# Eight transposes of the residual in one group, and the row of scales by transposes

## The chip, the cores and the metric

The kernel runs on one core of a Trainium2 chip. The metric is the device time of the whole program in microseconds, the median of several runs. Engines are named as the profile names them: PE is TensorE, PEld its weight loads, DVE is VectorE, ACT is ScalarE, POOL is GpSimd, SP is SyncE.

## What is computed

256 tokens of width 1024 pass through two blocks, all in fp32. The first is a layer of its own, the second has four layers. Each layer is a mixer and an FFN around a residual x. Cut to what matters here:

```python
def first_block(x, ...):
    x = x + 0.5 * _swiglu(_rmsnorm(x, n1_g), ffn1_w_in, ffn1_w_out)
    h = _rmsnorm(x, n2_g)
    ...                                   # two attention mixers on h @ w_in
    x = x + merged @ w_out
    x = x + 0.5 * _swiglu(_rmsnorm(x, n3_g), ffn2_w_in, ffn2_w_out)
    return _rmsnorm(x, nf_g)

def second_block(h, ...):
    for i in range(4):                    # stick-breaking, conv, GLA, stick-breaking
        m = mixer_i(rms_norm(h, gains[i, 0]))
        h = h + rms_norm(m, gains[i, 1])
        f = jnp.square(jax.nn.relu(rms_norm(h, gains[i, 2]) @ w_up)) @ w_down
        h = h + rms_norm(f, gains[i, 3])
    return h
```

## The kernel before

Every product of an activation and a weight matrix is made of three matmuls on rounded halves (`split_mm`, lines 2081 to 2087): high times high, high times low, low times high. ACT makes the high half of each weight part (`split_hi`, line 682 or 677), DVE the low half (`split_lo`, line 1263 or 1260). The order of work is written out by hand for each engine, as one list of stages that every engine walks through: "gated" and "squared" (FFNs), "lin" (input projections, with the mixer's small matmuls woven in), "out" (output projections), and "bound", the boundary between two of them where x is updated.

At a boundary x (`x`, two token tiles of 128 by 1024, held with tokens on the partitions) gets the result of the stage before added by DVE in two halves of 512 columns (lines 1314, 1318 or 1323, semaphore `x_half`). It is then turned, so that the next stage finds the model width on the partitions: `turn_half(s, t, half)` (line 2313) waits for that half of token tile t and issues four 128 by 128 transposes into one PSUM bank. ACT copies the bank to `xhi` (`turned_hi`, line 819), DVE subtracts for `xlo` (`turned_lo_half`, line 1297), and the first matmuls of the next stage wait for `xlo` of half 0 at k = 0 and of half 1 at k = 4 (`turned`). The norm's scale is applied later, when results leave PSUM, so the turn does not wait for it.

There are eleven boundaries with a turn. The four transposes of a half are placed between matmuls that are there anyway:

- token tile 0, in the last matmuls of the stage before, once its own accumulation is over. In the five output projections this is the last of four accumulations (`(t, c) == (1, 1)`), at k = 2 and 4, or 4 and 6 after the stick-breaking mixer (lines 2510, 2664, 2747, 2913). In the FFNs it is `after_tile1` in the tail of the down projection, at the places 2 and 3 (first gated FFN), 4 and 5 (second gated FFN, whose boundary also holds the final norm of the first block) or 4 and 6 (squared FFNs) of `x_at` (lines 2278 to 2289). The first boundary has no stage before it and turns both halves of tile 0 at once.
- token tile 1, in the second job of the next stage (`first_jobs`, `turns_tile1`), at k = 4 and 6, for every stage.

In a squared FFN most of the hidden layer is computed with the hidden units on the partitions, and so the scales of the 256 tokens are needed as a row that is the same on all partitions. `rows_of_scales` (line 2151) makes it: for each token tile, a matmul of a column of scales, broadcast to 128 by 128, with the identity. ACT copies it from PSUM (line 757). There are four squared FFNs. The same trick with 16 partitions stands in `gla_low` (line 2778).

Of the kernel before, what the change touches and what calls it, by code (L numbers as in the profile page):

```python
# [15 lines left out]
P = 128  # L16
# [252 lines left out]
def build(nc, x_in, w_parts, gains, first_in, const_in, suffix_in, bias_line, conv_w, gla_low, gla_up, gla_b, out):  # L269
    STAGES, TOTAL = stage_list()  # L270

    with ExitStack() as ctx:
# [25 lines left out]
        stat = sb("stat", [P, 10, 6])  # L298
# [13 lines left out]
        RS, NEG_RS = 7, 8  # L312
# [1758 lines left out]
        def _(pe):  # L2071
# [41 lines left out]
            def first_jobs(s, bank_of, parts_of):  # L2113

                turn = s["turns_here"]

                def tile0(k):
                    if k % 4 == 0:
                        turned(s, 0, k // 4)

                def tile1(k):
                    if k % 4 == 0:
                        turned(s, 1, k // 4)

                def turns_tile1(k):
                    if k in (4, 6):
                        turn_half(turn, 1, k // 2 - 2)

                if turn["add"] is None:
                    for half in range(2):  # L2130
                        turn_half(turn, 0, half)
                    keep_clock(6, 9)
                counted_job(0, bank_of(0, 0), parts_of(0), tile0)
                counted_job(0, bank_of(1, 0), parts_of(1), turns_tile1)
                counted_job(1, bank_of(0, 1), parts_of(0), tile1)
                counted_job(1, bank_of(1, 1), parts_of(1))

            def ffn(s, gated):
# [12 lines left out]
                def rows_of_scales():  # L2151

                    pe.wait_ge(norm_ready, s["norms"])
                    for t in range(NT):
                        ins = nc.tensor.matmul(ps[:, 3, t * P:(t + 1) * P],
                                               stat[:, RS, ROW_NORM + t:ROW_NORM + t + 1].to_broadcast([P, P]), ident,
                                               start=True, stop=True)
                    ins.then_inc(row_ps, 1)

                def up_turned(i, j, u):  # L2160
# [114 lines left out]

                places = [(i, j, kk) for i in tail for j in range(downs) for kk in range(2)]
                turn_at = {places[1]: 0, places[3]: 1}
                x_at = {}
                if nxt is not None:
                    low, high = (4, 5) if nxt["final"] else (2, 3) if gated else (4, 6)  # L2280
                    x_at = {places[low]: 0, places[high]: 1}

                def after_tile0(i, j, kk):
                    if not kind_turned and (i, j, kk) in turn_at:
                        turn_hidden(iters - 1, turn_at[i, j, kk])

                def after_tile1(i, j, kk):
                    if (i, j, kk) in x_at:
                        turn_half(nxt, 0, x_at[i, j, kk])

                down_tile(0, tail, after_tile0)
                down_tile(1, tail, after_tile1)
# [169 lines left out]
            def ab_tail(s, mix, out):  # L2462

                n0, turn, nxt = out["n_part"], s["then"], out["turn_next"]

                def rows_a(t, ks):
                    for k in ks:
                        n = s["n_part"] + k // 2
                        if k == 0:
                            pe.wait_ge(lin_evac, mix["n_lin"])  # L2470
                            if t == 1:
                                pe.wait_ge(o_lo_ready, 8)
                        if t == 0:
                            weights(n)
                            pe.wait_ge(o_lo_ready, k + 1)
                        for c in range(2):
                            ins = split_mm(ps[:, 4 + 2 * t + c, :], OHI[:, k, t * P:(t + 1) * P], OLO[:, k, t * P:(t + 1) * P],
                                           n, 2 * (k % 2) + c, k == 0, k == 3)
                        if k == 3:
                            ins.then_inc(br_ready, 1)  # L2480
                        elif (t, k) == (1, 1):
                            ins.then_inc(w_used, 1)

                def rows_b(t, ks):
                    for k in ks:
                        n = s["n_part"] + 2 + k // 2
                        if k == 0:
                            pe.wait_ge(biased, 8)
                            pe.wait_ge(pt_ready, 8)
                        if t == 0:  # L2490
                            weights(n)
                            pe.wait_ge(o_lo_ready, k + 5)
                        for c in range(2):
                            ins = split_mm(ps[:, 2 * t + c, :], OHI[:, k + 4, t * P:(t + 1) * P], OLO[:, k + 4, t * P:(t + 1) * P],
                                           n, 2 * (k % 2) + c, k == 0, k == 3)
                        if k == 3:
                            ins.then_inc(br_tile, 1)
                        elif (t, k) == (1, 1):
                            ins.then_inc(w_used, 1)

                def rows(t, c, ks):
                    for k in ks:
                        n = n0 + 2 * c + k // 4
                        if t == 0 and k % 4 == 0:
                            weights(n)
                        if c == 0 and k % 4 == 0:
                            turned(out, t, k // 4)
                        if c == 1 and k == 0:
                            turned(out, t, 1)
                        if (t, c) == (1, 1) and k in (2, 4):  # L2510
                            turn_half(nxt, 0, k // 2 - 1)
                        ins = split_mm(ps[:, 2 * t + c, :], xhi[:, k, t * P:(t + 1) * P], xlo[:, k, t * P:(t + 1) * P],
                                       n, k % 4, k == 0, k == KT - 1)
                        if t == 1 and k == 3:
                            ins.then_inc(w_used, 1)
                        if k == KT - 1:
                            ins.then_inc(acc_ready, 1)

                ab_weights_turn(6)
                ab_values(mix, 5)  # L2520
                rows_a(0, range(0, 3))
                ab_weights_turn(7)
                ab_values(mix, 6)
                rows_a(0, [3])
                rows_b(0, [0])
                ab_values(mix, 7)
                rows_b(0, range(1, 4))
                rows_a(1, [0, 1])
                turn_half(turn, 0, 0)
                rows_a(1, [2])  # L2530
                rows_b(1, [0])
                rows_a(1, [3])
                rows(0, 0, [0])
                turn_half(turn, 0, 1)
                rows(0, 0, [1])
                rows_b(1, [1])
                rows(0, 0, [2, 3])
                rows_b(1, [2])
                rows(0, 0, [4])
                rows_b(1, [3])  # L2540
                rows(0, 0, range(5, 8))
                rows(0, 1, [0])
                turn_half(turn, 1, 0)
                rows(0, 1, range(1, 8))
                turn_half(turn, 1, 1)
                rows(1, 0, range(0, 8))
                rows(1, 1, range(0, 8))
# [105 lines left out]
            def sb_out(s, mix):  # L2653
# [3 lines left out]
                def rows(t, c, ks):  # L2657
                    for k in ks:
                        n = n0 + 2 * c + k // 4
                        if t == 0 and k % 4 == 0:  # L2660
                            weights(n)
                        if (t, c) == (0, 0) and k % 2 == 0:
                            pe.wait_ge(xlo_ready, 4 * mix["n_xt"] + k // 2 + 1)
                        if (t, c) == (1, 1) and k in (4, 6):
                            turn_half(nxt, 0, k // 2 - 2)
                        ins = split_mm(ps[:, 2 * t + c, :], xhi[:, k, t * P:(t + 1) * P], xlo[:, k, t * P:(t + 1) * P],
                                       n, k % 4, k == 0, k == KT - 1)
                        if t == 1 and k == 3:
                            ins.then_inc(w_used, 1)
                        if k == KT - 1:  # L2670
                            ins.then_inc(acc_ready, 1)
# [64 lines left out]
            def conv_out(s, mix):  # L2736
# [3 lines left out]
                def rows(t, c, ks):  # L2740
                    for k in ks:
# [2 lines left out]
                            weights(n)  # L2744
                        if (t, c) == (0, 0) and k % 2 == 0:
                            pe.wait_ge(xlo_ready, 4 * mix["n_xt"] + k // 2 + 1)
                        if (t, c) == (1, 1) and k in (2, 4):
                            turn_half(nxt, 0, k // 2 - 1)
                        ins = split_mm(ps[:, 2 * t + c, :], xhi[:, k, t * P:(t + 1) * P], xlo[:, k, t * P:(t + 1) * P],
                                       n, k % 4, k == 0, k == KT - 1)  # L2750
                        if t == 1 and k == 3:
# [148 lines left out]
            def gla_out(s, mix):  # L2900
# [3 lines left out]
                def rows(t, c, ks):  # L2904
                    for k in ks:
# [4 lines left out]
                            turned(s, t, k // 4)  # L2910
                        if (t, c) == (0, 1) and k == 4:
                            turned(s, 0, 1)
                        if (t, c) == (1, 1) and k in (2, 4):
                            turn_half(nxt, 0, k // 2 - 1)
                        ins = split_mm(ps[:, 2 * t + c, :], xhi[:, k, t * P:(t + 1) * P], xlo[:, k, t * P:(t + 1) * P],
                                       n, k % 4, k == 0, k == KT - 1)
                        if t == 1 and k == 3:
# [112 lines left out]
```

## Time and profile before

| | |
|---|---|
| median of 3 runs | 1747.32 us (1746.93 to 1747.36) |
| the profiled execution, whole time | 1747.31 us |
| its span, first to last instruction | 1745.2 us |
| PE busy | 1731.1 us (99%) |
| PEld busy | 1428.5 us (82%) |
| DVE busy | 1182.1 us (68%) |
| ACT busy | 1040.5 us (60%) |
| POOL busy | 142.9 us (8%) |
| DMA | 310.38 MB, mean 178 GB/s |

The busy time of PE counts every matmul from its start to its modelled end, and neighbouring matmuls overlap: a matmul of 512 columns is listed with 0.39 us and its successor starts 0.23 us later. What a group of instructions takes of the time is therefore read from starts, or from the chain that ended last, which counts each piece from the release of the one before. Rows of the timeline merge neighbouring instructions of one line into one, with their number behind the x. The chain's rows are merged in the same way, and its starts lie a little later than the timeline's (it counts ends).

### The profile page before, as it was taken

What the parts mean: (1) busy time and instruction counts of PE and PEld (TensorE: products, weight loads), DVE (VectorE), ACT (ScalarE), POOL (GpSimd) and SP (SyncE); (2) the same over time, 40 slices, a digit from 0 to 9 for tenths busy, and PEclk for the clock granted to TensorE, in tenths of its full rate; (3) what the DMA queues carried; (4) which work ended last, traced back from release to release, by engine and by line L of the source; (5) the groups of instructions that cost most, each with busy time, mean ns of one, the idle gap of its engine ahead of it and who ended that gap; (6) DMA issues with size and microseconds to landing.
All of it is one profiled execution on the core that took longest, in us unless ns stands there. A gap on an engine that the chain in (4) does not pass through costs nothing.

```text
span 1745.2 us, 22576 instructions
## 1 busy us (share of the span) xinstructions
PE 1731.1 (99%) x8589; PEld 1428.5 (82%) x8589; DVE 1182.1 (68%) x1674; ACT 1040.5 (60%) x1650; POOL 142.9 (8%) x121
## 2 busy tenths in 40 slices
PE   8999999999999999999999999999999999999998
PEld 7888887788888877888888888888888888778887
DVE  6756567777666777766577766587776657777664
ACT  7755567757565766644475644477664447666542
POOL 0000010200000010211000111002021100102110
PEclk9999999999999999999999999999999999999999
DMA  8545454255554533555544555453455555335551
GB/s 317 202 183 193 156 206 145 97 193 183 203 188 155 224 116 126 201 186 184 188 184 169 214 188 188 168 205 146 157 191 187 190 181 194 123 119 211 189 192 73
DMA packets 44907, 310.38 MB, mean 178 GB/s; under 512 B 5232, under 2 KB 5616, under 8 KB 8320
## 3 DMA queue, kind: packets, MB, share of 16 engines
q1 hardware_dynamic: 44384, 307.79, 47.9%
q8 instruction: 68, 1.11, 0.2%
q0 software_dynamic: 272, 1.05, 0.2%
q14 instruction: 39, 0.32, 0.1%
q10 hardware_dynamic: 144, 0.11, 0.0%
HBM read 307.88 MB, written 1.05 MB: 177 GB/s over the span
## 4 chain that ended last, share of the span: by engine, by line
PE 97%; DMA 1%; DVE 1%; ACT 1%; issue 0%; SPq 0%; DVEq 0%; ACTq 0%
PE ps L2085 25%; PE ps L2087 24%; PE ps L2086 24%; PE ps L2174 10%; PE ps L2176 5%; PE ps L2323 1%; DMA raw<-in_w_parts 1%; PE ps L2199 1%; PE ps L2588 1%; PE ps L2574 1%; PE ps L2602 1%; PE ps L2411 0%; PE ps L2560 0%; DVE wlo L1263 0%; PE ps L2590 0%; PE ps L2458 0%
## 5 line engine op out<-in xcount | busy, mean ns | idle before, releaser
L1263 DVE SCALAR_TENSOR_TENSOR wlo<-raw,first,whi 128x512 fp32r<-128x512 f32 x704 | 500.8, 773 | 124.2 <-ACT whi L682 123.6
L682 ACT ACTIVATE whi<-raw,first 128x512 fp32r<-128x512 f32 x704 | 449.6, 713 | 101.4 <-PE ps L2087 81.2
L2085 PE MATMUL ps<-whi,xs 128*128 128x512 f32 x1184 | 477.1, 403 | 1.3 <-DVE wlo L1263 1.2
L2087 PE MATMUL ps<-whi,xs 128*128 128x512 f32 x1184 | 462.6, 391 | 0.0
L2086 PE MATMUL ps<-wlo,xs 128*128 128x512 f32 x1184 | 461.6, 390 | 0.0
L1260 DVE TENSOR_TENSOR wlo<-raw,whi 128x2048 fp32r<-128x2048 f32 x110 | 251.6, 2307 | 69.8 <-ACT whi L677 69.7
L2085 PE MATMUL ps<-whi,hhi 128*128 128x512 f32 x720 | 282.9, 393 | 0.4 <-DVE hlo L1391 0.3
L2087 PE MATMUL ps<-whi,hlo 128*128 128x512 f32 x720 | 280.8, 390 | 0.0
L2086 PE MATMUL ps<-wlo,hhi 128*128 128x512 f32 x720 | 280.5, 390 | 0.0
L2174 PE MATMUL ps<-xs,whi 128*128 128x512 f32 x768 | 273.4, 400 | 0.0
L2085 PEld LDWEIGHTS ps<-whi,xs 128*128 128x128 f32 x1184 | 222.6, 188 | 49.8 <-issue 4.8
L2087 PEld LDWEIGHTS ps<-whi,xs 128*128 128x128 f32 x1184 | 222.3, 188 | 47.9
L2086 PEld LDWEIGHTS ps<-wlo,xs 128*128 128x128 f32 x1184 | 223.0, 188 | 41.1
L677 ACT ACTIVATE whi<-raw 128x2048 fp32r<-128x2048 f32 x110 | 209.5, 1912 | 74.5 <-PE ps L2087 62.2
L2176 PE MATMUL ps<-xs,wlo 128*128 128x256 f32 x768 | 215.7, 281 | 0.0
L2174 PEld LDWEIGHTS ps<-xs,whi 128*128 128x128 f32 x768 | 144.3, 188 | 35.1
L2085 PEld LDWEIGHTS ps<-whi,hhi 128*128 128x128 f32 x720 | 135.2, 188 | 29.2 <-DVE hlo L1391 0.9
L2087 PEld LDWEIGHTS ps<-whi,hlo 128*128 128x128 f32 x720 | 135.2, 188 | 29.2
L2086 PEld LDWEIGHTS ps<-wlo,hhi 128*128 128x128 f32 x720 | 135.3, 188 | 27.0
L2176 PEld LDWEIGHTS ps<-xs,wlo 128*128 128x128 f32 x768 | 145.1, 189 | 0.8
L740 ACT ACTIVATE arena<-ps 128x512 f32<-128x512 f32 x48 | 28.7, 598 | 150.0 <-PE ps L2176 150.0
L1409 DVE TENSOR_TENSOR arena<-ps,arena 128x512 f32<-128x512 f32 x48 | 33.2, 691 | 113.8 <-ACT arena L740 113.8
(233 smaller groups left out, 1321.2 us busy)
## 6 DMA issues: line engine op xcount, KB each, us to landing
raw<-in_w_parts SPq DMA_DIRECT2D x285, 1024.0 KB, 4.8
gain<-in_gains SPq DMA_DIRECT2D x10, 512.0 KB, 6.4
x<-in_x SPq DMA_DIRECT2D x2, 512.0 KB, 6.7
raw<-in_w_parts SPq DMA_DIRECT2D x2, 512.0 KB, 6.3
arena<-in_bias_line POOLq DMA_DIRECT2D x1, 1024.0 KB, 10.7
out<-x SPq DMA_DIRECT2D x4, 256.0 KB, 2.1
const<-in_const_in SPq DMA_DIRECT2D x1, 288.0 KB, 13.3
proj<-in_suffix_in SPq DMA_DIRECT2D x1, 128.0 KB, 13.2
```

Of the source, the lines that this page charges most:

```text
L677: nc.scalar.activation(whi[n % HIS][:], raw[n % LOS][:], ACT.Copy).then_inc(hi_ready, 1)
L682: nc.scalar.activation(whi[n % HIS][:, cols], raw[n % LOS][:, cols], ACT.Copy, scale=gcol[:, COLUMNS[n] + kk:COLUMNS[n] + kk + 1]).then_in ...
L740: nc.scalar.activation(LOWER[u], turned_banks(u, 1), ACT.Copy).then_inc(tcopy_ready, 1)
L1260: nc.vector.tensor_tensor(lo[:], whole[:], hi[:].bitcast(F32), ALU.subtract).then_inc(lo_ready, 1)
L1263: nc.vector.scalar_tensor_tensor(out=lo[:, cols], in0=whole[:, cols], scalar=gcol[:, COLUMNS[n] + kk:COLUMNS[n] + kk + 1], in1=hi[:, cols] ...
L1409: nc.vector.tensor_tensor(LOWER[u], turned_banks(u, 0), LOWER[u], ALU.add).then_inc(tsum_ready, 1)
L2085: nc.tensor.matmul(out_ap, a_hi, wh, start=first, stop=False)
L2086: nc.tensor.matmul(out_ap, a_hi, wl, start=False, stop=False)
L2087: return nc.tensor.matmul(out_ap, a_lo, wh, start=False, stop=last)
L2174: nc.tensor.matmul(ps[:, 4 + m, :], whi[n % HIS][:, cols], xs[:, k, :, :].rearrange("p h n -> p (h n)"), start=(k == 0), stop=False)
L2176: ins = nc.tensor.matmul(ps[:, 4 + m, 0:SEQ], wlo[n % LOS][:, cols], xhi[:, k, :], start=False, stop=(k == KT - 1))
L2199: ins = nc.tensor.transpose(ps[:, hidden_bank(s, i, t), k * P:(k + 1) * P], H[i % 2][:, t, k * P:(k + 1) * P], ident)
```

## The change

In every place where half 0 and half 1 of a token tile were turned by two groups of four transposes with matmuls between them, both are now turned one behind the other, as a group of eight. Each half keeps its own wait, its own PSUM bank and its own semaphore increment. In the output projections the group stands at k = 3 (k = 5 after the stick-breaking mixer), in the FFN tails and in the first jobs where half 0 stood. The row of scales is written by `nc.tensor.transpose` of the broadcast column in place of `nc.tensor.matmul` with the identity.

```diff
                 def turns_tile1(k):
-                    if k in (4, 6):
-                        turn_half(turn, 1, k // 2 - 2)
+                    if k == 4:
+                        for half in range(2):
+                            turn_half(turn, 1, half)
...
                     for t in range(NT):
-                        ins = nc.tensor.matmul(ps[:, 3, t * P:(t + 1) * P],
-                                               stat[:, RS, ROW_NORM + t:ROW_NORM + t + 1].to_broadcast([P, P]), ident,
-                                               start=True, stop=True)
+                        ins = nc.tensor.transpose(ps[:, 3, t * P:(t + 1) * P],
+                                                  stat[:, RS, ROW_NORM + t:ROW_NORM + t + 1].to_broadcast([P, P]), ident)
                     ins.then_inc(row_ps, 1)
...
-                x_at = {}
+                x_at = None
                 if nxt is not None:
-                    low, high = (4, 5) if nxt["final"] else (2, 3) if gated else (4, 6)
-                    x_at = {places[low]: 0, places[high]: 1}
+                    low = 4 if nxt["final"] else 2 if gated else 4
+                    x_at = places[low]
...
                 def after_tile1(i, j, kk):
-                    if (i, j, kk) in x_at:
-                        turn_half(nxt, 0, x_at[i, j, kk])
+                    if (i, j, kk) == x_at:
+                        for half in range(2):
+                            turn_half(nxt, 0, half)
...
-                        if (t, c) == (1, 1) and k in (4, 6):
-                            turn_half(nxt, 0, k // 2 - 2)
+                        if (t, c) == (1, 1) and k == 5:
+                            for half in range(2):
+                                turn_half(nxt, 0, half)
```

The last hunk is that of `sb_out`. `ab_tail`, `conv_out` and `gla_out` have the same with `k in (2, 4)` before and `k == 3` after.

## Rows read from the trace of the kernel before

**Rows 1.** The page: TensorE's busy time, its slices and its granted clock.
```profile
PE 1731.1 (99%) x8589; PEld 1428.5 (82%) x8589; DVE 1182.1 (68%) x1674; ACT 1040.5 (60%) x1650; POOL 142.9 (8%) x121
...
PE   8999999999999999999999999999999999999998
...
PEclk9999999999999999999999999999999999999999
```

**Rows 2.** Waits of TensorE: who waited for whom, us in total, times, longest.
```profile
PE ps L2085 <- DVE wlo L1263: 1.2, 3, 0.7
...
PE ps L2085 <- DVE xs L1297: 0.2, 1, 0.2
```

**Rows 3.** The chain that ended last, groups of transposes: start us, us, what.
```profile
249.14 0.87 PE ps L2404 x8
...
392.73 0.44 PE ps L2323 x4
...
713.50 0.44 PE ps L2155 x4
719.59 1.31 PE ps L2199 x12
```

**Rows 4.** The chain from 685 to 687, first and last of eleven rows.
```profile
684.87 0.23 PE ps L2087
...
687.14 0.44 PE ps L2323 x4
```

**Rows 5.** Timeline at the final-norm boundary: start us, us, engine, line, op, out<-in, count.
```profile
569.09 0.39 PE L2087 MATMUL ps<-whi,hlo 128*128 128x512 f32 x1
...
569.32 0.60 PE L2323 MATMUL ps<-first,x 128*128 128x128 f32 x4
...
569.67 0.47 PE L2085 MATMUL ps<-whi,hhi 128*128 128x512 f32 x1
...
569.99 0.39 PE L2086 MATMUL ps<-wlo,hhi 128*128 128x512 f32 x1
...
570.58 0.69 DVE L1297 TENSOR_TENSOR xs<-ps,xs 128x512 fp32r<-128x512 f32 x1 [0.46 <-ACT xs L819]
...
571.46 0.19 PEld L2085 LDWEIGHTS ps<-whi,xs 128*128 128x128 f32 x1
...
571.77 0.60 ACT L819 ACTIVATE xs<-ps 128x512 fp32r<-128x512 f32 x1 [1.22 <-PE ps L2323]
```

**Rows 6.** Timeline of TensorE around a group of eight transposes.
```profile
248.75 0.39 PE L2087 MATMUL ps<-whi,xs 128*128 128x512 f32 x1
248.98 1.03 PE L2404 MATMUL ps<-first,proj 128*128 128x128 f32 x8
...
250.08 0.39 PE L2086 MATMUL ps<-wlo,xs 128*128 128x512 f32 x1
```

**Rows 7.** Timeline, the row of scales.
```profile
713.33 0.61 PE L2155 MATMUL ps<-first,stat 128*128 128x128 f32 x4
```

**Rows 8.** Timelines of the updates of x, final boundary and GLA output.
```profile
566.06 1.42 DVE L1323 SCALAR_TENSOR_TENSOR x<-x,stat,gain 128x512 f32<-128x512 f32 x2
...
1252.44 1.41 DVE L1318 SCALAR_TENSOR_TENSOR x<-arena,stat,x 128x512 f32<-128x512 f32 x2
...
1253.99 0.60 PE L2323 MATMUL ps<-first,x 128*128 128x128 f32 x4
```

**Rows 9.** Timeline at the end of the first stick-breaking output projection.
```profile
686.98 0.60 PE L2323 MATMUL ps<-first,x 128*128 128x128 f32 x4
...
688.43 0.68 DVE L1297 TENSOR_TENSOR xs<-ps,xs 128x512 fp32r<-128x512 f32 x1
...
690.41 0.19 PEld L2085 LDWEIGHTS ps<-whi,xs 128*128 128x128 f32 x1
```

**Rows 10.** Timeline of TensorE at the start of the kernel.
```profile
4.82 1.97 PE L2323 MATMUL ps<-first,x 128*128 128x128 f32 x8 [4.82 <-DMA first<-in_first_in]
...
8.97 0.77 PE L2085 MATMUL ps<-whi,xs 128*128 128x512 f32 x1 [0.26 <-DVE wlo L1263]
```

More of the change, by code:

```diff
@@ L2509, in rows @@
                             turned(out, t, 1)
-                        if (t, c) == (1, 1) and k in (2, 4):
-                            turn_half(nxt, 0, k // 2 - 1)
+                        if (t, c) == (1, 1) and k == 3:
+                            for half in range(2):
+                                turn_half(nxt, 0, half)
                         ins = split_mm(ps[:, 2 * t + c, :], xhi[:, k, t * P:(t + 1) * P], xlo[:, k, t * P:(t + 1) * P],
@@ L2663, in rows @@
                             pe.wait_ge(xlo_ready, 4 * mix["n_xt"] + k // 2 + 1)
-                        if (t, c) == (1, 1) and k in (4, 6):
-                            turn_half(nxt, 0, k // 2 - 2)
+                        if (t, c) == (1, 1) and k == 5:
+                            for half in range(2):
+                                turn_half(nxt, 0, half)
                         ins = split_mm(ps[:, 2 * t + c, :], xhi[:, k, t * P:(t + 1) * P], xlo[:, k, t * P:(t + 1) * P],
@@ L2746, in rows @@
                             pe.wait_ge(xlo_ready, 4 * mix["n_xt"] + k // 2 + 1)
-                        if (t, c) == (1, 1) and k in (2, 4):
-                            turn_half(nxt, 0, k // 2 - 1)
+                        if (t, c) == (1, 1) and k == 3:
+                            for half in range(2):
+                                turn_half(nxt, 0, half)
                         ins = split_mm(ps[:, 2 * t + c, :], xhi[:, k, t * P:(t + 1) * P], xlo[:, k, t * P:(t + 1) * P],
@@ L2912, in rows @@
                             turned(s, 0, 1)
-                        if (t, c) == (1, 1) and k in (2, 4):
-                            turn_half(nxt, 0, k // 2 - 1)
+                        if (t, c) == (1, 1) and k == 3:
+                            for half in range(2):
+                                turn_half(nxt, 0, half)
                         ins = split_mm(ps[:, 2 * t + c, :], xhi[:, k, t * P:(t + 1) * P], xlo[:, k, t * P:(t + 1) * P],
```

## The prediction

> **What bounds the kernel now.** I read the page's list of busy times first. TensorE is busy for 1731.1 of the 1745.2 us, no other engine above 68%, every one of the 40 slices but the first and the last shows a nine for it, and the granted clock shows a nine throughout [rows 1]. A busy engine can still hide short waits, so I read the waits of TensorE next: apart from the first DMA at the start of the kernel [rows 10] nothing there is above 1.2 us, the wait for split weights, and the copies of the turned residual (line 1297) account for 0.2 us, once [rows 2]. So what counts for the time is how long TensorE needs for its own instructions. Something that reaches another engine sooner gives nothing, unless TensorE had been waiting for it; something that reaches another engine later costs only what exceeds the slack ahead of the next wait of TensorE.
>
> The chain that ended last is therefore almost all TensorE, and gives the net time of each group of transposes: four take 0.44 us, eight in a row 0.87, twelve 1.31 [rows 3].
>
> **The merged groups.** Eleven residual boundaries turn x. Ten of them turned token tile 0 in two groups of four (the first boundary had its two together already), and all eleven turned tile 1 so. That makes 21 merges. No transpose is added or taken away: 176 before and after, with the same waits, now issued one behind the other. What can be saved is what a group costs beyond its transposes, the way in and the way out. The timeline shows it. At 569.09 a matmul of 512 columns starts, four transposes start at 569.32, the next matmul is listed at 569.67 and its successor only at 569.99 [rows 5]. From 569.09 to 569.99 is 0.90 us; two matmuls at their usual distance (ten in 2.27 us from 684.87 to 687.14 [rows 4]) would be 0.454. The group costs 0.446. The group of eight at 248.98, by the same reading from 248.75 to 250.08, costs 1.33 less 0.454, 0.876 us [rows 6]. Two fours cost 0.89, an eight 0.875: a merge saves about 0.01 us, and the chain's 0.44 twice against 0.87 says the same. The rows are rounded to 0.01, so I bound it by 0 and 0.02. 21 merges give 0.2 us, between 0 and 0.4. The early start of the matmul behind a group (569.67) is not a gain that is paid twice: the instruction is listed with 0.47 instead of 0.39 and its successor stands where it would have stood.
>
> **The row of scales.** At four places (one in each squared FFN) two calls of a full fp32 matmul broadcast the scales. The two calls of one place are listed as four instructions at 713.33, so a call runs as two [rows 7]. The chain gives the four 0.44 us [rows 3]. Transposes of this form run as one instruction per call (a group of four calls is listed x4 [rows 5]), at 0.109 us each. Two of them then cost 0.22, and each place saves 0.22. Four places: 0.88 us. The bounds: 0 if a transpose of a broadcast column is also issued as two (no transpose in the trace has a broadcast source; the matmul at 713.33 read the same broadcast column without any delay), and 1.3 if the instructions were twice as fast again. I take 0.88, because all transposes in the trace, whatever their source, stand at 0.109.
>
> The Trainium skill, TensorE: Matmul & The Clock Gate, in its table of terms, says that the transpose mode is four times faster for FP32. The rows support a factor of two, 0.22 us a call against 0.109 [rows 3]. By the page's factor the four places would save 0.33 us each, 1.3 in all, and the result would be 1745.8.
>
> **What moves in time.** In the five output projections the two groups sat two steps of k apart and now share the step between them. Half 0 is turned three matmuls (0.68 us) later, half 1 a little earlier. In the three kinds of FFN tail both stand where half 0 stood, and half 1 comes six or twelve matmuls, 1.4 or 2.7 us, earlier; so does half 1 of tile 1 in every first job, by 1.4 us. There are two questions.
>
> Does TensorE now wait for x? The tightest place is 1253.99: DVE's two updates of x run from 1252.44 for 1.41 us, so the second half is there at 1253.85 [rows 8]. It is now needed after the first four transposes have been issued, at a step that itself lies 0.68 us later. Counted only to the start of the group, at 1254.67, the slack is 0.8 us. At the final boundary, where half 1 is turned earlier than before, the two updates run from 566.06 for 1.42 us and are over at 567.48, and the eight transposes start at 569.3 [rows 5, 8]. No wait.
>
> Does the next stage wait for half 0? Its first matmul needs half 0 copied by ACT (0.60) and subtracted by DVE (0.69). At the stick-breaking output the group started at 686.98, DVE worked from 688.43 to 689.12, since it was still busy with weights, and the next stage's first weight load stands at 690.41 [rows 9]. The group now starts at 687.66; its fourth transpose ends 0.60 later, at 688.26, ACT ends at 688.88 and DVE at 689.6. 0.8 us of slack are left. At the boundary with the final norm half 0 does not move, but here the slack is the smallest: DVE ends at 571.27, the weight load of the next stage stands at 571.46 [rows 5]. ACT's copy of half 1 will now run beside that subtraction instead of after it. If the two slowed each other, 0.19 us is what can be lost before TensorE waits. Half 1 is needed only at k = 4 and is now ready earlier than before.
>
> Since ACT's idle time ahead of the second copy goes (1.22 us ahead of 571.77 [rows 5]), its squares and its next splits start about half a microsecond sooner. TensorE was not waiting for them. I cost that at nothing.
>
> **The sum.** The profiled execution took 1747.31 us, 2.11 more than its span of 1745.2; the median of the three runs is 1747.32, so the two bases are the same. 1747.31 - 0.88 - 0.2 = 1746.2 us. That is 0.06% less. About 0.2%, or 3.5 us, is what a measurement of this kernel can tell from no change, and this lies far inside.
>
> **Rivals.**
> The broadcast stays at two instructions, so that this part of the change does nothing. Only the merges are left: 1747.1. For it: no row of a broadcast transpose. Against: the x4 rows of all other transposes.
> A wait takes the place of what was saved. The next stage's first matmul waits for half 0 at the five projections and the final boundary. It decides from the point where the chain of copies is longer by more than 0.8 us (0.19 at the final one). The most that I can find is a whole extra copy ahead of half 0, 0.63 us, which costs 0.45 at the final boundary and nothing at the others: 1746.7. Against: ACT and DVE both work in the order of halves.
> The clock falls: eight transposes in a row make TensorE lose its full clock. At the start of the kernel eight transposes take 1.97 us in place of 1.03 as listed at 248.98, and the matmul at 8.97 is still listed with 0.77 [rows 6, 10]; the granted clock shows a nine there too [rows 1], but by the durations this is the level of 1.2 and not of 2.4 GHz, for some 4.7 us (4.82 to past 8.97). A fall of that length costs 2.35 us. Two of them, less the 1.1 saved, already make 3.6 us; one at each of the 21 places would give 1747.31 - 1.1 + 49.4 = 1795.6. This is the case that ends slower than before, and it decides from two falls on. Against it stand the group of eight at 248.98 and the twelve of 1.31 us, both under a granted clock of nine tenths or more [rows 1, 3, 6].
> The Trainium skill, on the same page in the part on PE-mode transpose, says that transposes do not count as a busy TensorE for the clock. The trace shows no fall behind twelve of them.
> The merges save more than the rows show, for instance the whole 0.08 by which the matmul behind a group is listed longer: 21 times 0.08 is 1.7, and the result 1744.7. Against: the eights and fours in the chain.
>
> **Chances.** Forecast 1746.2: 0.77. Broadcast as before: 0.06. A factor of four in the transposes: 0.03. A wait at the boundaries: 0.07. More from the merges: 0.04. Clock: 0.03. All but the last lie within 0.2% of before; 0.01 of the fifth, were the gain of a merge twice what I can find in a row, would leave it. Faster by over 0.2%: 0.01, within: 0.96, slower: 0.03. The range takes in the cases next to the forecast and the scatter of the runs shown (0.4 us): 1745.2 to 1747.5.
>
> **What will show it.** TensorE's chain should hold groups of eight at 0.87 where it had two of 0.44, and 0.22 at the row of scales, whose line should count eight instructions instead of sixteen. The waits of TensorE should stay at six kinds with line 1297 at 0.2 us. The span should be near 1744.1. Wrong would be: sixteen instructions at the row of scales; a wait for the copies behind 571; matmuls at double distance behind a group of eight; or a time that moves by several us, which would mean that some wait that I count as slack was not.

## The result, and the profile after

The changed kernel takes 1744.86 us (median of 20 runs, 1744.56 to 1745.52) where the kernel before takes 1747.27 (20 runs, 1746.84 to 1747.77). The ratio is 0.9986, with a 95% interval of 0.998 to 0.9992: 2.4 us less. The forecast was 1746.2, 1.1 us less than the execution it started from, with a range down to 1745.2. The change stays within 0.2%, as forecast, but it brings twice what was worked out, and the time lies below the range.

The page of the changed kernel answers to [rows 1], its waits of TensorE to [rows 2]:

```profile
span 1742.7 us, 22560 instructions
...
PE 1728.4 (99%) x8581; PEld 1428.0 (82%) x8581; DVE 1181.8 (68%) x1674; ACT 1039.4 (60%) x1650; POOL 142.2 (8%) x121
...
PEclk9999999999999999999999999999999999999999
```

```profile
PE ps L2085 <- DVE wlo L1263: 1.3, 3, 0.6
...
PE ps L2085 <- DVE xs L1297: 0.2, 1, 0.2
```

The span is 2.5 us shorter. The waits are the same to 0.1 us, the clock is the same, and the instructions of TensorE are fewer by eight, as they should be. So nothing that waited has stopped waiting: the time came out of TensorE's own sequence. The groups are what the forecast said, 0.87 us for the eight at 392.35 against twice 0.44 [rows 3], 0.22 for the row of scales against 0.44. Chain of the changed kernel, groups of transposes (start us, us, what):

```profile
392.35 0.87 PE ps L2324 x8
...
712.92 0.22 PE ps L2156 x2
...
718.70 1.31 PE ps L2199 x12
...
991.85 1.31 PE ps L2199 x12
...
1285.96 1.31 PE ps L2199 x12
...
1585.48 1.31 PE ps L2199 x12
```

The twelve transposes behind the row of scales come four times, once in each layer of the second block, and make good marks. The chain of the kernel before has them here:

```profile
719.59 1.31 PE ps L2199 x12
...
993.29 1.31 PE ps L2199 x12
...
1287.96 1.31 PE ps L2199 x12
...
1588.00 1.31 PE ps L2199 x12
```

The lead of the changed kernel is 0.89, 1.44, 2.00 and 2.52 us. Each layer brings 0.55 us, and a layer holds one row of scales and four merges. By the forecast it should have been 0.22 and 0.04, 0.26. The groups themselves measure as forecast, which points to what follows them. One such place can be read straight from the chains. From the row of scales to the twelve, the kernel before takes 719.59 - 713.50 = 6.09 us [rows 3], the changed one 718.70 - 712.92 = 5.78. That is 0.31 less, of which the row itself explains 0.22: the same 32 matmuls between the two marks run 0.09 us faster, although nothing was done to them.

The two questions about moved work came out as reckoned. Timeline of the changed kernel at the end of the first stick-breaking projection, the place of [rows 9]:

```profile
687.15 1.03 PE L2324 MATMUL ps<-first,x 128*128 128x128 f32 x8
687.78 1.09 ACT L819 ACTIVATE xs<-ps 128x512 fp32r<-128x512 f32 x2 [2.17 <-PE ps L2324]
...
688.41 1.29 DVE L1297 TENSOR_TENSOR xs<-ps,xs 128x512 fp32r<-128x512 f32 x2 [0.41 <-ACT xs L819]
...
689.85 0.19 PEld L2085 LDWEIGHTS ps<-whi,xs 128*128 128x128 f32 x1
```

Both halves of the copy and of the subtraction now run without a gap. DVE ends half 0 near 689.1 and the next stage's first weight load is at 689.85: 0.8 us of slack, as worked out. And no wait for x (lines 1314, 1318, 1323) stands among the waits of TensorE.

### The profile page after: what moved, and what is told of

Read it like the earlier page. It is cut to its first block, busy times and chain, and to the rows that moved or that the text cites. A ratio compares the mean times of both kernels' runs of the same rounds, so it can differ in the third digit from the quotient of the medians.

```text
span 1742.7 us, 22560 instructions
## 1 busy us (share of the span) xinstructions
PE 1728.4 (99%) x8581; PEld 1428.0 (82%) x8581; DVE 1181.8 (68%) x1674; ACT 1039.4 (60%) x1650; POOL 142.2 (8%) x121
## 4 chain that ended last, share of the span: by engine, by line
PE 97%; DMA 1%; DVE 1%; ACT 1%; issue 0%; SPq 0%; DVEq 0%; ACTq 0%
PE ps L2085 25%; PE ps L2087 24%; PE ps L2086 24%; PE ps L2174 10%; PE ps L2176 5%; PE ps L2324 1%; DMA raw<-in_w_parts 1%; PE ps L2199 1%; PE ps L2590 1%; PE ps L2576 1%; PE ps L2604 1%; PE ps L2412 0%; PE ps L2562 0%; DVE wlo L1263 0%; PE ps L2592 0%; PE ps L2459 0%
```

## The experiments

The theory to be tested, formed on the trace above: a group of transposes leaves something behind. The matmuls after it stand a few ns further apart than in steady running, for a limited number of them, and a merge saves one such tail. The rivals: the size of a group was right at 0.01 us and the rest is elsewhere; or the tail exists, but it comes from ACT and DVE, which at that moment read the turned bank and write the operands of the matmuls.

**The merges alone.** The row of scales is put back:

```diff
-                        ins = nc.tensor.transpose(ps[:, 3, t * P:(t + 1) * P],
-                                                  stat[...].to_broadcast([P, P]), ident)
+                        ins = nc.tensor.matmul(ps[:, 3, t * P:(t + 1) * P],
+                                               stat[...].to_broadcast([P, P]), ident, start=True, stop=True)
```

> The 21 merges alone, the row of scales by matmuls as before. The whole change took 2.4 us off, twice what I forecast. Theory (settling): behind every group of transposes the next ten or so matmuls stand a few ns further apart than in steady running (0.235 to 0.228 us instead of 0.2267), so a group costs some 0.05 us beyond its transposes and not 0.01; a merge saves one such tail. Expected: 21 times 0.05, 1.0 to 1.2 us below the kernel before, span near 1744.1. Rival (my forecast was right on the merges and the rest came from the row of scales or from elsewhere): 0.2 us, span near 1745.0. Rival (the difference is scatter between programs): no fixed number, and this run and the next don't add up to 2.5 us.

Measured: 1746.53 us against 1747.27 (ratio 0.9995, 0.9986 to 1.0004), span 1744.3, 0.9 us shorter. The interval of the runs takes in 1, so by themselves they don't tell 0.7 us from nothing. The chain shows more:

```profile
719.22 1.31 PE ps L2200 x12
...
992.77 1.31 PE ps L2200 x12
...
1287.24 1.31 PE ps L2200 x12
...
1587.07 1.31 PE ps L2200 x12
```

The lead over the kernel before is 0.37, 0.52, 0.72 and 0.93. From the first mark to the last there are twelve merges and no row of scales, and the lead grows by 0.56: 0.047 us for a merge. The forecast had 0.01.

**The row of scales alone.** The groups of four as before, the row by transposes.

> The row of scales by transposes alone, the groups of four as before. Settling theory: 0.22 us at each of four places for the two instructions less, and 0.1 to 0.14 more at each because the alternating matmuls behind it run in a shorter rhythm; 1.4 us in all, span near 1743.8. Forecast of the sum: 0.9 us, span 1744.3. With the run of the merges alone the two gains should add up to 2.5 us.

Measured: 1745.85 us (ratio 0.9992, 0.9983 to 1.0), 1.4 less, span 1743.8, 1.4 shorter. The chain at the marks:

```profile
719.22 1.31 PE ps L2198 x12
...
992.57 1.31 PE ps L2198 x12
...
1286.90 1.31 PE ps L2198 x12
...
1586.60 1.31 PE ps L2198 x12
```

A lead of 0.37, 0.72, 1.06 and 1.40: 0.35 us at each place, not 0.22. The two halves of the change add up to 2.3 of the 2.5 us of span. The last 0.2 us is no more than what the start of the kernel scatters: at 39 us, with one merge behind it, the changed kernel is 0.29 ahead of the kernel before, and the next run, in which nothing is changed up to 713 us, is 0.19 ahead there.

**Is it the kind of instruction or the way in?** On the kernel before, each of the two transposes is issued twice:

```diff
-                        ins = nc.tensor.matmul(ps[:, 3, t * P:(t + 1) * P],
-                                               stat[...].to_broadcast([P, P]), ident, start=True, stop=True)
+                        for _ in range(2):
+                            ins = nc.tensor.transpose(ps[:, 3, t * P:(t + 1) * P],
+                                                      stat[...].to_broadcast([P, P]), ident)
```

> As the run with the row alone, but each of the two transposes of the row is issued twice, so four transposes stand where four matmul instructions stood, 0.44 us as before. If the longer rhythm of the alternating matmuls behind the row (0.120/0.240 against 0.117/0.230 in the timeline) is left by the fp32 matmuls, this run has the short rhythm and gains some 0.1 us at each place, 0.4 us in all. If it hangs on how many instructions went before (the phase at which the pipeline is entered), it has the long rhythm and the time of before, 1747.3.

Measured: 1747.35 us (ratio 1.0, 0.9991 to 1.0008), span 1745.2, and the twelve stand at 719.59, 993.28, 1287.94 and 1588.00, within 0.02 us of before. So it is not the fp32 matmuls of the identity that leave the longer rhythm behind them. At this place four instructions, of either kind, lead into the long rhythm, and two transposes into the short one.

**The opposite of the change.** On the kernel before, the eight transposes of a token tile stand in four groups of two, in the first jobs and the output projections (`turn_half` gets the range of transposes it issues):

```diff
-                    if k in (4, 6):
-                        turn_half(turn, 1, k // 2 - 2)
+                    if k >= 4:
+                        turn_pair(turn, 1, k - 4)
```

> The opposite of the change, on the kernel before: in the five output projections and in all eleven first jobs the eight transposes of a token tile stand in four groups of two with three matmuls between them, in place of two groups of four. 32 groups more, no transpose more. Settling theory: each group costs 0.013 us at the way in and out and a tail that the next group cuts short after three matmuls (0.02 us), so 0.03 each and about 1 us above the kernel before. If a group costs only 0.01 us: 0.3 us above, which the span can just show. The copies of half 0 wait for its fourth transpose, 0.7 us later in the first jobs, where nothing is due.

Measured: 1748.04 us (ratio 1.0003, 0.9994 to 1.0012), span 1746.3, 1.1 longer. The size is the expected one, but not for the expected reason. Waits of TensorE and of its weight loads in this run:

```profile
PE ps L2085 <- DVE hlo L1391: 0.8, 2, 0.5
```

```profile
PEld ps L2199 <- DVE arena L1403: 0.5, 2, 0.3
```

The first was 0.3, once, before. The second was not there before: DVE ends its part of the hidden layer (line 1403) at 39.25 and 413.27, 0.6 and 1.1 us later than before, and the transposes of it are held up by 0.2 and 0.3 us. Against this one wait for `wlo` is gone (0.9 in place of 1.2 in total). Some 0.7 us of the 1.1 are therefore waits. The chain says where the rest can be, first and last mark:

```profile
720.59 1.31 PE ps L2199 x12
...
1589.12 1.31 PE ps L2199 x12
```

The lag behind the kernel before is 1.00 at the first mark, with 14 of the 32 groups more ahead of it, and 1.12 at the last. Between the two, where the waits are as before, 18 groups more cost 0.12 us, 0.007 each and not 0.03. That the span grew by 1.1 us, as expected, is luck. The same can be read at each place, from the matmul ahead of a token tile's eight transposes to the fourteenth behind them, less 0.1085 for a transpose and 0.2267 for a matmul. The 21 places cost 0.076 us on average as two groups of four (kernel before), 0.038 as one group of eight (changed kernel), and 0.095 as four groups of two (16 places of this run). So a merge saves one tail, 0.038 (0.043 for the twelve between the marks). Splitting further costs only 0.01 for each group more: the next group comes after three matmuls and leaves no room for the longer tail.

**The cost of a group by itself.** In the two gated FFNs idle transposes stand between matmuls of 512 columns. The bank is one that the following job overwrites, and no engine reads them:

```diff
...
+                def idle_transposes(k):
+                    if k == 0:
+                        for _ in range(next(sizes)):
+                            nc.tensor.transpose(ps[:, 4, 0:P], ident, ident)
...
-                    counted_job(t, up_bank(i, t), place["up", i])
+                    counted_job(t, up_bank(i, t), place["up", i], idle_transposes if t == 0 and i >= 3 else None)
```

> The cost of a group by itself. In the two gated FFNs, sixteen groups of transposes of the identity are put at the start of the job of token tile 0, between matmuls of 512 columns, into the PSUM bank that the job then overwrites. No engine reads them. Sizes 1, 2, 3, 4, 6, 8, 12, 4 in the first FFN and 5, 7, 9, 10, 11, 16, 8, 4 in the second, 120 transposes in all. If the tail comes from TensorE itself, matmuls behind these groups stand at 0.235 to 0.228 for up to ten matmuls as behind the real ones, its length changes with the size, and the span grows by 120 times 0.109 plus 16 times 0.03 to 0.06, 13.6 to 14.0 us. If the tail comes from ACT and DVE, which read the turned bank and write the operands of the matmuls meanwhile, the matmuls behind these groups keep 0.227, and the span grows by 13.1 to 13.3 us.

The sizes add up to 110 transposes, not 120 as the expectation has it. With 110 the two expectations are 12.5 to 12.9 us and 12.0 to 12.2 us. Measured: the span is 1758.0, 12.8 longer; the one time is 1760.07. That is 110 times 0.109 and 16 times 0.05. The timeline of TensorE behind the group of four at 101.87:

```profile
101.64 0.39 PE L2087 MATMUL ps<-whi,hlo 128*128 128x512 f32 x1
101.87 0.60 PE L2149 MATMUL ps<-first 128*128 128x128 f32 x4
102.22 0.47 PE L2085 MATMUL ps<-whi,xs 128*128 128x512 f32 x1
102.53 0.39 PE L2086 MATMUL ps<-wlo,xs 128*128 128x512 f32 x1
102.76 0.40 PE L2087 MATMUL ps<-whi,xs 128*128 128x512 f32 x1
...
105.30 0.39 PE L2086 MATMUL ps<-wlo,xs 128*128 128x512 f32 x1
```

and behind the group of three at 84.73:

```profile
84.73 0.49 PE L2149 MATMUL ps<-first 128*128 128x128 f32 x3
84.98 0.48 PE L2085 MATMUL ps<-whi,xs 128*128 128x512 f32 x1
...
87.34 0.39 PE L2086 MATMUL ps<-wlo,xs 128*128 128x512 f32 x1
```

The matmul at 105.30 is the fourteenth behind the four. With four times 0.109 and thirteen times 0.227 it would stand at 105.26 if there were no tail. The one at 87.34 is the eleventh behind the three: 84.73 and three times 0.109 and ten times 0.227 is 87.33. So the tail is there with no reader at all, and its length changes from group to group. Over the sixteen groups, read as above from the matmul ahead to the fourteenth behind, a group costs 0.02 to 0.064 us beyond its transposes, 0.045 on average. That settles it against the copies of ACT and DVE. Read to the nanosecond, the distances behind the first matmul have an order: nearly all groups run through the end of the same row of distances, 229, 233, 236, 224, 231, 236, 228, 233, 231 ns, and then 227. The groups differ in how far into this row they enter, and that doesn't go by the size: eight transposes entered it once at its start and once further in. The group of sixteen in the same run starts at 517.81 and is 1.66 us ahead of the next matmul (519.47). The matmuls behind keep 0.23 us, and the granted clock of that stretch is 1.00 (the third figure from the end; the last two are the DMA engines' share and GB/s):

```profile
517.00:522.00 5.00, 5.00 (x32) 4.35 (x31) 3.97 (x6) 2.87 (x5) 0.00 (x0) 1.00 0.56 203
```

**More of the same.** The changed kernel, with `gla_low`'s row by transposes and eight pairs of transpose groups in the mixers merged, for instance

```diff
-                if at == (3, 0, 5):
-                    conv_turn(s, 0)
-                elif at == (3, 0, 7):
-                    conv_turn(s, 1)
+                if at == (3, 0, 6):
+                    conv_turn(s, 0)
+                    conv_turn(s, 1)
```

> The changed kernel with more of the same: the row of scales of the GLA mixer by transposes, and eight pairs of transpose groups in the mixers (two of four pairs before each convolution copy, the gate pair, the first GLA pair, two pairs in each of the two stick-breaking layers) as groups of eight. Settling theory: 0.22 us for the row, eight times 0.05 for the merges, 0.6 us below the changed kernel, 3.1 below the one before, unless a copy that now comes later makes TensorE wait. If a merge saves 0.01: 0.3 us below the changed kernel.

> The changed kernel again, on the same chip as the run above, to compare the two. 2.4 us below the kernel before.

Measured on one chip: 1744.21 us for this version and 1744.76 for the changed kernel, against 1747.2 before (ratios 0.9983, 0.9974 to 0.9992, and 0.9986, 0.9977 to 0.9995). The medians are 0.55 us apart, 0.6 was expected from 0.05 a merge and 0.3 from 0.01. All 11 runs of this version (up to 1744.34) lie below all 11 of the changed kernel (from 1744.45), so there is a difference. It fits the larger value better, but it does not part the merges from the row.

**The rhythm of alternating matmuls.** The row of scales is followed by matmuls that alternate between 512 and 256 columns. Each squared FFN also has five stretches of 32 such pairs, twenty in all. The changed kernel gets 0 to 8 idle transposes ahead of each:

```diff
+                        if (j, u, kk) == (0, 0, 0) and i >= 3:
+                            for _ in range(((0, 1, 2, 3, 4), (5, 6, 1, 2, 3), (1, 2, 7, 8, 4), (2, 1, 3, 5, 1))[s["n_rows"]][i - 3]):
+                                nc.tensor.transpose(ps[:, 4, 0:P], ident, ident)
```

> The changed kernel with 0 to 8 transposes of the identity ahead of each long stretch of alternating matmuls (32 pairs, five stretches in each of the four squared FFNs; 64 transposes in all), into the bank that the stretch then overwrites. In the runs so far a pair takes 0.3533 us everywhere except behind the two transposes of the row of scales, where it takes 0.347. If the rhythm depends on how the stretch is entered, the pairs behind some sizes (two among them) run at 0.347 to the end of the stretch, 0.2 us less per stretch, and those behind four at 0.3533. If the short rhythm has to do with the row of scales itself (its source, its bank, its reader), all twenty stretches stay at 0.3533 and the span grows by 64 times 0.109 and twenty tails, 7.0 to 7.6 us.

The sizes add up to 61, not 64, which makes the second expectation 6.7 to 7.3 us. Measured: the span is 1746.9, 4.2 longer than the changed kernel's. Two stretches of the same length, each from the last plain matmul ahead to the first behind. The changed kernel, with nothing ahead:

```profile
736.60 0.39 PE L2087 MATMUL ps<-whi,hlo 128*128 128x512 f32 x1
...
748.12 0.40 PE L2085 MATMUL ps<-whi,hhi 128*128 128x512 f32 x1
```

With one idle transpose ahead:

```profile
758.94 0.40 PE L2087 MATMUL ps<-whi,hlo 128*128 128x512 f32 x1
759.17 0.28 PE L2172 MATMUL ps<-first 128*128 128x128 f32 x1
...
770.39 0.39 PE L2085 MATMUL ps<-whi,hhi 128*128 128x512 f32 x1
```

11.52 us without it, 11.45 with it: more work in less time. The pairs stand 0.347 us apart behind this one and 0.353 in the other, from the first to the last. There are two steady rhythms, and once in one of them the stretch stays in it. The row of scales is not needed for the short one. The size of the group does not fix the rhythm: behind two, three and five it came out both ways, behind one it was the short one in all five cases.

**One idle transpose ahead of every long stretch**, on the version with more merges.

> The run with more merges, and one idle transpose of the identity ahead of each of the twenty long stretches of alternating matmuls. In the run with the sizes every stretch behind a single transpose (five of them) ran at 0.347 us a pair and took 11.32 to 11.34 us with the transpose, against 11.40 without one. Rhythm theory: adding this work takes 20 times 0.07, 1.4 us, off: span near 1740.8, time 4.4 below the kernel before. If the short rhythm there was luck of the places, the span stays within 0.5 of 1742.2 or grows by up to 2.2 us.

Measured: 1743.54 us (ratio 0.9979, 0.997 to 0.9988), span 1741.7, 0.5 less than without them. A third of what was expected. Of the twenty stretches eight stayed in the long rhythm, among them the third of the first layer:

```profile
781.21 0.39 PE L2087 MATMUL ps<-whi,hlo 128*128 128x512 f32 x1
781.44 0.27 PE L2171 MATMUL ps<-first 128*128 128x128 f32 x1
...
792.86 0.40 PE L2085 MATMUL ps<-whi,hhi 128*128 128x512 f32 x1
```

That is 11.65 us, 0.13 more than with nothing ahead. (The expectations read a stretch between other marks and have it some 0.11 us shorter; the differences are the same.) What ran ahead of the group decides as well: the second layer's stretch at i = 5 and the last layer's at i = 7 had a single transpose in the run before too, and were short there; here they are long. In the third layer (GLA) the long ones are i = 4 and 7, in the other three i = 5 and 7.

**Another order at the start of the stretch**, no work added, five orders at five places of each layer. Written short, with `wide` and `narrow` for the matmul of 512 and the one of 256 columns, the order at i = 5:

```diff
-                        wide(a), narrow(a), wide(b), narrow(b)
+                        if i == 5 and (j, u) == (0, 0) and kk < 2:
+                            wide(a), wide(b), narrow(a), narrow(b)
+                        else:
+                            wide(a), narrow(a), wide(b), narrow(b)
...
```

> The changed kernel, no work added, but in the long stretches of alternating matmuls another order at their start: both wide matmuls of the first step before both narrow ones (i = 3), the same with the narrow ones swapped (i = 4), in the first two steps (i = 5), in the second step alone (i = 6), in all steps (i = 7). If the rhythm hangs on the phase at the entry alone, some of these stretches run at 0.347 us a pair and take 11.19 us in place of 11.40, in all four FFNs alike. If only a transpose can shift it, the first four kinds stay at 0.3533; for i = 7 I expect the same mean as now.

Measured: span 1739.7, 3.0 less than the changed kernel; the one time is 1741.79. The first two orders (i = 3 and 4) change nothing. The other three leave the stretch shorter in all four layers. Timeline for i = 5:

```profile
781.15 0.39 PE L2087 MATMUL ps<-whi,hlo 128*128 128x512 f32 x1
781.38 0.62 PE L2174 MATMUL ps<-xs,whi 128*128 128x512 f32 x2
781.83 0.40 PE L2179 MATMUL ps<-xs,wlo 128*128 128x256 f32 x2
782.07 0.63 PE L2174 MATMUL ps<-xs,whi 128*128 128x512 f32 x2
...
792.47 0.40 PE L2085 MATMUL ps<-whi,hhi 128*128 128x512 f32 x1
```

11.32 us against 11.52, with the same 64 matmuls. No transpose is needed to shift the rhythm, against the rival. For i = 7, where I expected the same mean, the stretch was shorter too (11.36).

**The version that comes out of it**: the order of i = 5 at all twenty long stretches, with the further merges.

> The run with more merges, and in each of the twenty long stretches of alternating matmuls the first two steps issue both wide matmuls before both narrow ones; no work added or left out. With this order all four stretches tried took 11.205 us in place of 11.400. Rhythm theory: 20 times 0.195, 3.9 us, off the run with more merges: span near 1738.3, time near 1740.3, 6.9 below the kernel before. If the stretch ahead decides as well, as with the single idle transposes, only part of the stretches change, and the gain is nearer 2 us.

Measured: 1739.25 us (1739.11 to 1739.66) against 1747.31, a ratio of 0.9954 (0.9941 to 0.9968), span 1737.5. That is 8.1 us below the kernel before and 5.6 below the changed one. All twenty stretches run short. The span gains 4.7 us over the version with more merges where 3.9 were expected. Each stretch is 0.20 us shorter (11.32 against 11.52), as expected, and the plain matmuls from its end to the next stretch take 0.05 less (10.66 against 10.72). Twenty times 0.25 are 5.0 us, of which 0.3 is lost ahead of the first stretch, where this execution came later.

## Why the prediction was wrong

**What bounds the kernel** held. TensorE's own sequence sets the time, no wait of the changed kernel appeared or went [rows 2], so what reached ACT or DVE sooner or later did not show in the time.

**The merged groups: this is the first step that failed**, with the sentence "a merge saves about 0.01 us". The reading stopped at the second matmul behind the group [rows 5, 6], because that one stands where the transposes alone would put it to 0.01 us, and the text concluded that a group costs nothing else. It measured 0.047 us for a merge over twelve of them and 0.93 at the last mark for all 21 (0.038 each, read place by place), where 0.2 was summed. The rows to see it were in the trace of before. Its timeline behind the group at 207.89:

```profile
207.89 0.60 PE L2323 MATMUL ps<-first,x 128*128 128x128 f32 x4
208.24 0.48 PE L2085 MATMUL ps<-whi,xs 128*128 128x512 f32 x1
208.56 0.39 PE L2086 MATMUL ps<-wlo,xs 128*128 128x512 f32 x1
...
210.18 0.39 PE L2087 MATMUL ps<-whi,xs 128*128 128x512 f32 x1
```

From 208.56 to 210.18 are seven matmuls in 1.62 us, 0.231 each, where steady running has 0.227 [rows 4]: 0.03 us that two rows next to each other can't show. The bound of 0 to 0.02 us was drawn from the rounding of rows, and not from what could lie outside the window. The prediction's own figures, 0.892 and 0.876, even gave 0.016 a merge, 0.3 for 21, and were rounded down to 0.01. A rival with 0.08 a merge was on the list, with a wrong reason and a chance of 0.04. That its time, 1744.7, lies next to the measured one is luck: it had twice too much for the merges and too little for the row.

**The row of scales: right in kind, mis-sized.** Here the term that failed is the 0.88 us. A transpose of a broadcast column runs as one instruction, and two of them take 0.22 us. But the place brings 0.35, because the 32 alternating matmuls behind it fall into the short rhythm (0.09), and the rest lies in the matmuls further on. Four places: 1.4 us, not 0.88. That two rhythms exist could not be read from the trace of before: all of its stretches run in the long one.

**The factor of four** of the Trainium skill (TensorE: Matmul & The Clock Gate, its table of terms): for a transpose in FP32 the trace does not agree. One broadcast went from 0.22 to 0.11 us, a factor of two. That a place brought 0.35 us, close to the 0.33 of this rival, is luck, since 0.13 of it lies in the matmuls behind.

**The rivals.** No wait took the place of what was saved: line 1297 is at 0.2 us as before. At the final boundary the slack shrank from 0.19 to 0.08 us (DVE ends half 0 at 570.88, the weight load stands at 570.95), which was still enough, and DVE took 0.69 us as before with ACT's copy beside it. The clock did not fall behind a group of eight in the changed kernel, nor behind sixteen idle transposes in a row. By the Trainium skill (the same page, the part on PE-mode transpose) transposes do not count as a busy TensorE; in groups of up to sixteen here that never showed.

**The range** reached down to 1745.2, by the sum and the cases next to it. With terms of 0.93 and 1.4 in place of 0.2 and 0.88 the same sum gives 1745.0, against the measured 1744.86.

## What to carry to other kernels

Where TensorE is the bound, read what a group of small instructions costs over the ten or twenty matmuls behind it, and between two marks that both kernels have, not at its edges: a merge was worth 0.04 to 0.05 us where the edges showed 0.01. Gather transposes into fewer groups where the slack of their readers allows it, and use a transpose and not an fp32 matmul with the identity to broadcast a column. In a long stretch of alternating shapes, work out the time of a pair and try another order in the first steps: here that was worth more (4.7 us) than all merges together, without a single instruction less.

## What was not expected of the hardware

- Behind a group of transposes matmuls of 512 columns take up to some ten places to get back to 0.227 us apart. With the way in, a group costs 0.02 to 0.064 us beyond its transposes (sixteen idle groups). It happens with no reader of the group, so the copies of ACT and DVE are not the cause. What decides where a group enters the row of distances was not found.
- Matmuls alternating between 512 and 256 columns have two steady rhythms, 0.353 and 0.347 us a pair. Which one a stretch gets is settled in its first steps and by what ran ahead of it, and lasts to its end. With the two wide matmuls first in the first two steps it was the short one in all twenty stretches; with a single transpose ahead it was in twelve of twenty. Why is open. In steady running each weight load (0.19 us) starts with the matmul ahead of it and its own matmul follows some 0.04 us behind the end of the load, so the distance may be one of the loads and not of the columns; no run tested that.
- Adding a transpose to a stretch that runs in the long rhythm can make it shorter: 11.45 us in place of 11.52.
